# A prefill-and-decode layer: eleven pairs of q, k, v projection chunks formed from seven block products

## The diff under test

For chunks 2 to 23 (pairs 1 to 11) the product of a pair, 256 weight columns by 1024 features by 288 tokens, is cut in two along each of its three dimensions and formed by Strassen's method in Winograd's form: seven block products of four 128x128 by 128x144 matmuls. The product with the first token half goes to one bank and is copied by ScalarE; other partial products are combined by VectorE with five additions per pair, seven instructions, each with one operand in PSUM; three of these additions come ahead of one of the last two products, which go on accumulating in the same banks. GpSimd forms four sums of weight blocks per pair (512 elements per partition each) in ring slots 4 and 5, so that the ring of these weights has four slots. VectorE forms the four sums of `hT` blocks once. The scalar work that VectorE did in three bursts between convolutions is spread over pairs, and its last part moves behind the first two pooling windows.

```diff
+FAST = range(1, NQKV // 2)
+HT, HK = T // 2, KD // 2
+P1, P6, P5, P7, P2, P3, P4 = range(1, 8)
+SUM2, SUM4, SUM7, SUM5, SUM6 = range(1, 6)
+SLOT_OF = [i % 4 if i < NQKV // 2 else i % RA for i in range(A_ITEMS)]
...
+        summed = gT[:, KD:2 * KD, :].rearrange("p c t -> p (c t)").rearrange("p (j k t) -> p j k t", j=4, k=HK)
+        parts = zT.rearrange("p c t -> p (c t)")[:, 0:6 * HT].rearrange("p (j u t) -> p j u t", j=2, u=3)
+
+        def weight_sums(i):
+            return slots[sums_slot(i)].rearrange("p (j k n) -> p j k n", j=4, k=HK)
...
+            def sum_weights(i):
+
+                w = slots[SLOT_OF[i]].rearrange("p (k n) -> p k n", k=KD)
+                a11, a12, a21, a22 = w[:, 0:HK, 0:P], w[:, HK:KD, 0:P], w[:, 0:HK, P:2 * P], w[:, HK:KD, P:2 * P]
+                s1, s2, s3, s4 = [weight_sums(i)[:, j] for j in range(4)]
+                pool.wait_ge(ring_in[SLOT_OF[i]], 16 * loads_in(SLOT_OF[i], i + 1))
+                if i - 2 in FAST:
+                    pool.wait_ge(S["proj"], product(i - 2, P4))
+                nc.gpsimd.tensor_tensor(s1, a21, a22, ALU.add).then_inc(S["pads"], 1)
+                pool.wait_ge(S["pads"], weights_summed(i, 1))
+                nc.gpsimd.tensor_tensor(s2, s1, a11, ALU.subtract).then_inc(S["pads"], 1)
+                nc.gpsimd.tensor_tensor(s3, a11, a21, ALU.subtract).then_inc(S["pads"], 1)
+                pool.wait_ge(S["pads"], weights_summed(i, 2))
+                nc.gpsimd.tensor_tensor(s4, a12, s2, ALU.subtract).then_inc(S["pads"], 1)
+
+            sum_weights(FAST[0])
...
+            old_columns(0)
+            old_columns(1)
+            for i in FAST:
+                raw_copy(2 * i - 2)
+                old_columns(2 * i)
+                raw_copy(2 * i - 1)
+                if i + 1 in FAST:
+                    sum_weights(i + 1)
+                old_columns(2 * i + 1)
...
+            def first_product(i):
+
+                act.wait_ge(S["proj"], product(i, P1))
+                nc.scalar.activation(parts[:, i % 2, 0], ps[0][:, 0:HT], ACT.Copy).then_inc(S["proj_free"], 1)
+
+            def first_tokens(i):
+
+                n = 2 * i
+                act.wait_ge(S["proj"], product(i, P2))
+                if n >= 3:
+                    act.wait_ge(S["conv"], n - 2)
+                    act.wait_ge(S["raw_cp"], n - 2)
+                else:
+                    act.wait_ge(S["pads"], 1)
+                nc.scalar.activation(E[n % 3][:, CW - 1:CW - 1 + HT], ps[0][:, 0:HT], ACT.Copy).then_inc(S["proj_free"], 1)
...
+                silu(2 * i - 2)
+                silu(2 * i - 1)
+                first_tokens(i)
...
+            def block_product(to, left, right, first=True):
+
+                for k in range(HK):
+                    last = mm(to[:, 0:HT], left[:, k, :], right[:, k, :], start=(first and k == 0), stop=(k == HK - 1),
+                              skip_group_check=True)
+                last.then_inc(S["proj"], 1)
+
+            def fast_pair(i, between):
+
+                w = slots[SLOT_OF[i]].rearrange("p (k n) -> p k n", k=KD)
+                a11, a12, a22 = w[:, 0:HK, 0:P], w[:, HK:KD, 0:P], w[:, HK:KD, P:2 * P]
+                b11, b21, b22 = hT[:, 0:HK, 0:HT], hT[:, HK:KD, 0:HT], hT[:, HK:KD, HT:T]
+                s1, s2, s3, s4 = [weight_sums(i)[:, j] for j in range(4)]
+                t1_, t2_, t3_, t4_ = [summed[:, j] for j in range(4)]
+                pe.wait_ge(ring_in[SLOT_OF[i]], 16 * loads_in(SLOT_OF[i], i + 1))
+                pe.wait_ge(S["proj_free"], free[2 * i - 1])
+                block_product(ps[0], a11, b11)
+                if i == FAST[0]:
+                    pe.wait_ge(S["ht_done"], KD + 4)
+                pe.wait_ge(S["pads"], weights_summed(i, 2))
+                block_product(ps[1], s2, t2_)
+                if i != FAST[0]:
+                    pe.wait_ge(S["sums"], added(i - 1, SUM5))
+                block_product(ps[4], s1, t1_)
+                between()
+                pe.wait_ge(S["pads"], weights_summed(i, 3))
+                if i != FAST[0]:
+                    pe.wait_ge(S["sums"], added(i - 1, SUM6))
+                block_product(ps[5], s3, t3_)
+                pe.wait_ge(S["proj_free"], free[2 * i])
+                block_product(ps[0], a12, b21, first=False)
+                pe.wait_ge(S["pads"], weights_summed(i, 4))
+                pe.wait_ge(S["sums"], added(i, SUM4))
+                block_product(ps[4], s4, b22, first=False)
+                pe.wait_ge(S["sums"], added(i, SUM7))
+                block_product(ps[5], a22, t4_, first=False)
...
+            for i in FAST:
+                fast_pair(i, {1: scalars, 2: scalars_back, 5: decay_sums, 9: squares_back}.get(i, nothing))
+                raw_flip(i - 1)
+                if i % 2 == 0 and i <= N_V // 2:
+                    squares(i // 2 - 1)
...
+            b11, b12, b21, b22 = hT[:, 0:HK, 0:HT], hT[:, 0:HK, HT:T], hT[:, HK:KD, 0:HT], hT[:, HK:KD, HT:T]
+            V.tensor_tensor(summed[:, 0], b12, b11, ALU.subtract).then_inc(S["ht_done"], 1)
+            V.tensor_tensor(summed[:, 2], b22, b12, ALU.subtract).then_inc(S["ht_done"], 1)
+            dve.wait_ge(S["ht_done"], KD + 1)
+            V.tensor_tensor(summed[:, 1], b22, summed[:, 0], ALU.subtract).then_inc(S["ht_done"], 1)
+            dve.wait_ge(S["ht_done"], KD + 3)
+            V.tensor_tensor(summed[:, 3], b21, summed[:, 1], ALU.subtract).then_inc(S["ht_done"], 1)
...
+            def later_tokens(n, src, bank):
+
+                e = E[n % 3]
+                dve.wait_ge(S["raw_cp"], n - 2)
+                V.tensor_tensor(e[:, CW - 1 + HT:CE], src[:, 0:TP - HT], bank[:, 0:TP - HT], ALU.add)
+                return V.tensor_tensor(e[:, CE:EW].rearrange("p (b r) -> p b r", b=BD)[:, :, CW - 1:],
+                                       src[:, TP - HT:HT].rearrange("p (b t) -> p b t", b=BD),
+                                       bank[:, TP - HT:HT].rearrange("p (b t) -> p b t", b=BD), ALU.add)
+
+            def add_u2(i):
+                p1, u2, u4 = [parts[:, i % 2, j] for j in range(3)]
+                dve.wait_ge(S["proj_free"], free[2 * i])
+                dve.wait_ge(S["proj"], product(i, P6))
+                V.tensor_tensor(u2, p1, ps[1][:, 0:HT], ALU.add).then_inc(S["sums"], 1)
+
+            def add_u4(i):
+                p1, u2, u4 = [parts[:, i % 2, j] for j in range(3)]
+                dve.wait_ge(S["proj"], product(i, P5))
+                dve.wait_ge(S["sums"], added(i, SUM2))
+                V.tensor_tensor(u4, u2, ps[4][:, 0:HT], ALU.add).then_inc(S["sums"], 1)
+
+            def add_u7(i):
+                dve.wait_ge(S["proj"], product(i, P7))
+                dve.wait_ge(S["sums"], added(i, SUM4))
+                later_tokens(2 * i + 1, parts[:, i % 2, 2], ps[5]).then_inc(S["sums"], 1)
+
+            def add_u5(i):
+                dve.wait_ge(S["proj"], product(i, P3))
+                later_tokens(2 * i, parts[:, i % 2, 1], ps[4]).then_inc(S["sums"], 1)
+
+            def add_u6(i):
+                dve.wait_ge(S["proj"], product(i, P4))
+                V.tensor_tensor(E[(2 * i + 1) % 3][:, CW - 1:CW - 1 + HT], parts[:, i % 2, 1], ps[5][:, 0:HT],
+                                ALU.add).then_inc(S["sums"], 1)
...
+            for i in FAST:
+                if i != FAST[0]:
+                    add_u5(i - 1)
+                conv(2 * i - 2, (0, 1))
+                if i != FAST[0]:
+                    add_u6(i - 1)
+                if i == 9:
+                    squares_in()
+                conv(2 * i - 2, (2, 3))
+                add_u2(i)
+                conv(2 * i - 1, (0, 1))
+                add_u4(i)
+                conv(2 * i - 1, (2, 3))
+                add_u7(i)
+                if i == 1:
+                    scalars_in()
+                if i == 2:
+                    scalars_by_token()
+                if i == 3:
+                    soft_first()
+                if i == 4:
+                    soft_second()
+                if i == 5:
+                    decays_in()
+                if i == 9:
+                    squares_by_token()
+                if i == 10:
+                    head_scales()
+            add_u5(FAST[-1])
+            conv(NQKV - 2, (0, 1))
+            add_u6(FAST[-1])
+            conv(NQKV - 2, (2, 3))
+            conv(NQKV - 1, (0, 1, 2, 3))
...
                     V.tensor_copy(by_row, ps[5][0:2 * H, 0:TP]).then_inc(S["row_ev"], 1)
+                    sample_scales()
+                if g == 1:
+                    sample_quarters()
```

More of the change, by code:

```diff
@@ L53, with loads_in, sums_slot, reader_ahead @@
 A_ITEMS = IN_ITEMS + BP_ITEMS + BD_ITEMS + WO_ITEMS
+FAST = range(1, NQKV // 2)
[3 more added lines that the diff above has]
+SLOT_OF = [i % 4 if i < NQKV // 2 else i % RA for i in range(A_ITEMS)]
+def loads_in(s, upto=A_ITEMS):
+    return sum(1 for i in range(upto) if SLOT_OF[i] == s)
+def sums_slot(i):
+    return 4 + i % 2
+def reader_ahead(i, s):
```

(165 more changed lines are left out.)

132 lines of the change are left out of this document (29 added, 103 removed).

## The program it belongs to

```python
h = rmsnorm(x, norm1_w)
proj = jnp.einsum('btd,de->bte', h, w_in)
u_pool, u_qkv, b_raw, a_raw, z, gate_pool, gate_delta = jnp.split(proj, SPLITS, axis=-1)
y_pool, pool_buf_new = pool_mix(u_pool, pool_buf, pos0, w_pool, pool_scale)
qkv, conv_buf_new = causal_conv(u_qkv, conv_buf, w_conv)      # width 4, then silu
...
o, s_new = gated_delta_chunked(q, k, v, g, beta, s0, chunk)
...
x = x + jnp.einsum('btd,de->bte', merged, w_out)
x = x + hier_moe(rmsnorm(x, norm2_w), ...)                    # 32 experts, top 2
```

## Where the time went without the edit

| | before |
|---|---|
| median of 3 runs | 620.95 us (619.54 to 621.3) |
| the profiled execution | 621.42 us, span 619.7 us |
| busy: TensorE matmul, weight load | 559.1 us (90%), 394.3 us (64%) |
| busy: VectorE, ScalarE, GpSimd | 251.3 us (41%), 138.4 us (22%), 67.4 us (11%) |
| chain that ended last | TensorE 71%, DMA 21% |

### Profiler output for the unedited kernel

One profiled execution on the slowest core, in us unless ns is written; L12 is line 12 of the kernel. 1 busy time (PEld: TensorE's weight loads), 2 busy tenths in 40 slices (PEclk: granted clock), 3 DMA queues, 4 the chain that ended last, 5 costly groups with the idle time before them and its releaser, 6 DMA issues.

```text
span 619.7 us, 11040 instructions
## 1 busy us (share of the span) xinstructions
PE 559.1 (90%) x4464; PEld 394.3 (64%) x4464; DVE 251.3 (41%) x675; ACT 138.4 (22%) x383; POOL 67.4 (11%) x172
## 2 busy tenths in 40 slices
PE   6999999999999999999999999999768777789773
PEld 5777777777788765568877688766244535265431
DVE  4464456761533616325632234733404040404034
ACT  3356333315841101023200022310001010000112
POOL 5101101012110180002000232200000000000000
PEclk9999999999999999999999999999969897979998
DMA  9952344427974072635277780999999999999992
GB/s 255 327 189 79 126 135 137 136 85 259 315 205 141 8 239 64 198 102 172 80 224 275 314 346 12 383 410 420 408 419 421 420 421 418 420 421 421 406 343 77
DMA packets 82578, 158.54 MB, mean 256 GB/s; under 512 B 11245, under 2 KB 65274, under 8 KB 70849
## 3 DMA queue, kind: packets, MB, share of 16 engines
q1 hardware_dynamic: 76812, 153.61, 67.2%
q10 hardware_dynamic: 5717, 4.23, 2.5%
HBM read 150.05 MB, written 7.96 MB: 255 GB/s over the span
## 4 chain that ended last, share of the span: by engine, by line
PE 71%; DMA 21%; SPq 3%; DVE 3%; issue 1%; ACT 0%; POOL 0%; DVEq 0%
PE ps L1181 34%; DMA arena<-in_w_up_dram 19%; PE ps L1746 7%; PE ps L1595 5%; PE ps L1614 5%; PE ps L1553 3%; PE ps L1144 2%; SPq L572 2%; DMA arena<-in_w_down_dram 2%; SPq L499 1%; PE ps L1336 1%; PE ps L1300 1%; PE ps L1821 1%; PE ps L1801 1%; PE ps L1758 1%
## 5 line engine op out<-in xcount | busy, mean ns | idle before, releaser
L1181 PE MATMUL ps<-arena 128*128 128x288 f32 x832 | 220.7, 415 | 1.1 <-DVE arena L1935 1.1
L1181 PEld LDWEIGHTS ps<-arena 128*128 128x128 f32 x832 | 154.0, 192 | 47.4 <-issue 6.3
L1746 PE MATMUL ps<-arena 128*32 128x256 f32 x1024 | 67.1, 422 | 31.2 <-DMA arena<-in_w_up_dram 29.9
L1746 PEld LDWEIGHTS ps<-arena 128*32 128x32 f32 x1024 | 39.0, 121 | 57.7 <-issue 43.8
L1955 DVE SCALAR_TENSOR_TENSOR arena<-arena 128x312 f32<-128x312 f32 x72 | 39.2, 545 | 2.5
L1758 PE MATMUL ps<-arena 128*128 128x128 f32 x336 | 38.7, 275 | 0.0
L1758 PEld LDWEIGHTS ps<-arena 128*128 128x128 f32 x336 | 38.1, 192 | 0.4 <-DVE arena L2495 0.4
L1144 PE MATMUL ps<-arena 128*128 128x128 f32 (+8 forms) x162 | 27.2, 285 | 10.7 <-DVE arena L2516 4.7
L1821 PE MATMUL ps<-arena 128*128 128x512 f32 x64 | 31.2, 618 | 1.9 <-ACT arena L1089 1.0
L1595 PE MATMUL ps<-arena 128*128 128x288 f32 x128 | 31.2, 406 | 0.0
L1801 PE MATMUL ps<-arena 128*32 128x512 f32 x256 | 29.3, 595 | 2.1 <-DMA arena<-in_w_down_dram 2.1
(11 more groups left out here) (372 smaller groups left out, 603.1 us busy)
## 6 DMA issues: line engine op xcount, KB each, us to landing
arena<-in_w_up_dram SPq DMA_DIRECT2D x32, 1024.0 KB, 17.2
arena<-in_w_gate_dram SPq DMA_DIRECT2D x28, 1024.0 KB, 18.4
arena<-in_w_down_dram SPq DMA_DIRECT2D x28, 1024.0 KB, 19.2
arena<-in_w_in_dram SPq DMA_DIRECT2D x26, 1024.0 KB, 5.7
out_dram<-arena SPq DMA_DIRECT2D x9, 512.0 KB, 7.3
arena<-in_w_branch_delta_dram SPq DMA_DIRECT2D x4, 1024.0 KB, 5.7
arena<-in_w_out_dram SPq DMA_DIRECT2D x4, 1024.0 KB, 5.2
arena<-in_w_gate_dram SPq DMA_DIRECT2D x8, 512.0 KB, 10.0
```

What stands on the lines that cost most here:

```text
L1181: last = mm(ps[n % 2][:, 0:T], w[:, k, P * (n % 2):P * (n % 2) + P], hT[:, k, :], start=(k == 0), stop=(k == KD - 1))
L1746: last = mm(to[CAP * e:CAP * e + CAP, 0:FE], xgT[u][:, k, CAP * e:CAP * e + CAP], w[e][:, k, :], start=(k == 0), stop=(k == KD - 1))
```

## Measured

Run time went up by 2.6%.

The kernel took 636.24 us (median of 4 runs, 635.2 to 636.53) against 620.81 us for the kernel before in the same runs: a ratio of 1.0255, 95% interval [1.0229, 1.028]. It became 15.4 us slower.

A forecast was written before the change was run, and what follows sets the result against it. The prediction took TensorE to bound the kernel where the change acts, never idle from 48 to 104 us. From 620.95 us it took 8.4 saved and added 2.5 of stalls, giving 615 us, range 609 to 631.

The forecast's parts named there:

- TensorE's saving: TensorE, pairs of chunks: 56 records of 0.125 us replace 32 of 0.2425, removing 0.76 us per pair, 8.4 us over eleven.
- the charge of 2.5 us for stalls: Start and seven pairs with a scalar burst: TensorE waiting for VectorE's sums was to add 2.5 us in all.
- the stages behind pass the difference on: Stages behind the changed one are started by TensorE's progress, so the 8.4 us saved should reach the kernel's end.
- VectorE's new instructions: VectorE, each pair: seven instructions at up to 0.345 us, at most 2.4 us, making 6.5 to 6.7 against TensorE's 7.0.
- GpSimd's cost: GpSimd, each pair: four sums, half the size of a 1.9 us one, cost 3.8 us, with copies 4.7 of 7.0.
- the two cases: Either GpSimd's sums leave VectorE's taps alone, 615 us, or they hold them up, near 630 us, four chances in ten.
- The sum that gave 615 us: Whole kernel: 620.95 less 8.4 us saved on TensorE plus 2.5 us of stalls comes to 615 us.
- the strongest way to the other side: GpSimd's sums delay VectorE's two-operand taps by 2 to 3 us, pair about 9 us, kernel near 630; four in ten.

## Looking back

### Why the prediction was wrong

The prediction was 615 us, faster, with a range of 609 to 631; the kernel took 636.24 us, above the range. The main cause: GpSimd's sums of weight blocks (four per pair) hold up VectorE's convolution taps whenever the two meet. With the sums in place the two-operand tap takes 953 ns on average in the stretch 48 to 104 us, for 545 before, VectorE is busy 51.2 of 56 us, and TensorE, which now needs VectorE's additions inside each pair, waits 9.8 us there. With these sums replaced by memsets, so that GpSimd only writes (busy 32.5 of the 56 us, 34.5 with the sums), the tap took 543 ns and the last pair ended 22.8 us sooner. "The stage" below is the projection up to TensorE's first pooling chunk.

- **TensorE's saving was right.** I reckoned 56 records of 0.125 us in place of 32 of 0.2425, 0.76 us less per pair and 8.4 in all. A pair that waits for nothing takes 7.04 us, 0.1257 a record. With GpSimd only writing, the stage ended 7.8 us ahead of before, so without the sums' effect the charge of 2.5 us for stalls at the start and at the scalar bursts was sufficient.
- **That the stages behind pass the difference on was right**: the first pooling chunk began 15.07 us later, and the kernel ended 15.4 us later. With GpSimd forming only half of each sum (other values, but as many expert products) the stage was 6.8 us ahead and the kernel 5.8 us faster (620.09 to 614.33).
- **VectorE's new instructions cost less than charged**: 304, 293 and 305 ns, and twice 266 and 180, which is 1.8 us per pair for at most 2.4. They have an operand in PSUM and are not held up: one that starts inside a sum takes 0.29 us.
- **GpSimd's cost was mis-sized.** I took half of a 1.9 us product of 1024 elements, 0.95 us, for a sum of 512. With VectorE idle beside it a sum takes 1.26 us (the one that starts at 19.82 us), and 1.38 to 1.47 us on average in the last three of a pair. The four of a pair are 5.6 us on average, not 3.8, so more taps fall beside a sum. That row multiplied by an operand spread over many elements; these sums read two full operands in four separate blocks.
- **The step that failed is the choice between the two cases.** The sum that gave 615 us put the effect of GpSimd's sums on VectorE's taps at nothing; it measured 2.8 us of longer taps per pair. The prediction named this collision as the strongest way to the other side and gave it four chances in ten, since no row of before shows two such instructions side by side. The Trainium skill, page "SBUF — State Buffer", section "Who interferes with whom", states the rule: a VectorE instruction with two SBUF inputs contends with a GpSimd instruction that reads SBUF, not with one that only writes it. These runs agree: the two-operand tap took 953 ns beside sums, 800 beside four copies per pair in their place, and 543 beside memsets, which only write. I should have given that case more than half.
- **That case was added up wrongly.** The prediction gave it 2 to 3 us more of VectorE per pair, a pair of about 9 us and a kernel near 630 us. The taps grew by 30.5 us over the stage, 2.8 per pair. From the first pair to that first pooling chunk the eleven pairs took 107.7 us for some 94.7 before, 1.2 us more each, which makes 8.9 us of the 7.76: both terms were about right. But eleven times 9 less 7.76 us is 13.6 us, and 620.95 + 13.6 is 635 us, not 630. So the top of the range, 631, lay under the prediction's own second case.
- **Two things lie in those 9 us that the case did not name.** The scalar bursts, charged only in the other case, have no slack left to go into: VectorE is busy 9.4 to 9.6 of every 10 us from 34 to 84 us. And TensorE, after waits of 2.0 to 2.6 us, runs at the lower clock: 16 records in 3.79 us, with a granted clock of 0.54, where 2.0 us is their time at the higher one. The clock's part is small. Behind the first dip of the clock and ahead of the last pair VectorE waited 3.6 us in all for TensorE's products or ScalarE's copies of them, and behind TensorE's last wait 16 records took 3.59 us, 1.6 more, on the path to the stage's end: some 5 us at most. With GpSimd only writing, the stretch 48 to 104 us has a granted clock of 1.00 for 0.93, which fits a low clock that comes of the waits.

What made the loss large was the two parts together. Sums like these alone, put into the kernel before, lengthened the tap to 1005 ns and cost 0.57% [0.29, 0.84], some 4 us; the block products without reading by GpSimd gain 7.8 us of the stage; together they lose 15.1. The new products make TensorE wait for VectorE within a pair of 7.0 us, and the sums push VectorE over those 7.0 us. With sums of half the size the taps still grow by 12.1 us, but VectorE falls below that bound, and the kernel, which then forms other values, takes 614.33 us, 0.9903 [0.9868, 0.9937] of before.

One thing was not tried: the whole sums placed so that they meet only VectorE's additions from PSUM. Whether the full change could gain in that way is open.

### What to carry to other kernels

Before moving element-wise work to an idle GpSimd, look at what VectorE does at that time: if it works from SBUF to SBUF, count GpSimd's time and VectorE's as one engine's, and ask whether the sum still fits under the engine that bounds the stage. Work with an operand in PSUM stayed free of this here (0.29 to 0.31 us in and out of the sums). Once the bounding engine waits for the helper within a step, the time of that step is a threshold for the helper: below it a delay costs next to nothing, above it what exceeds it reaches the end. Here 4.1 us more of tap time, from memsets to half sums, moved the stage by 0.9 us, and the next 18.4 us, from half sums to whole ones, by 21.9, the lower clock included.

### What the hardware showed that was not expected

A GpSimd instruction that only writes also holds up VectorE's single-operand tap: beside memsets `TENSOR_SCALAR` took 736 ns on average for 436, while the two-operand tap kept its 543. The timeline of that run:

```profile
73.98 0.95 POOL L712 MEMSET arena<- 128x1024 f32 x1
74.02 1.09 DVE L2119 TENSOR_SCALAR arena<-arena 128x312 f32<-128x312 f32 x1 [0.73 <-ACT arena L970]
74.99 1.01 POOL L714 MEMSET arena<- 128x1024 f32 x1
...
75.15 0.54 DVE L2121 SCALAR_TENSOR_TENSOR arena<-arena 128x312 f32<-128x312 f32 x1
```

The `TENSOR_SCALAR` lasts for the memset and 0.18 us more; the next tap runs inside a memset at its usual 0.54 us. So which VectorE instruction is held depends on what GpSimd does: in these runs sums and copies, which read and write, held both kinds (with copies the single-operand tap took 604 ns), and memsets, which only write, held the single-operand kind. The Trainium skill's page "SBUF — State Buffer", section "Who interferes with whom", states that VectorE contends with GpSimd in its two-port modes, which it says `tensor_scalar` can enter; the run agrees, with 0.38 us alone (the shortest was 0.376) and 1.09 beside a memset.
